# A decoder layer on one core: stores moved over two stage seams, and the last three pieces of the expert stage put in another order

### What is the reference?

```python
# per token: q, k, v, indexer and HGRN2 columns from one projection
q, k, v, qi, ki, wi, hq, hf, hi, hg = _project(h, w_in, idx_k_g, pos)      # k is also an output
a = _rmsnorm(attend(q, k, v, qi, wi, ki), attn_out_g)                      # sparse attention, samples over 2048 past keys
r, s_T = _hgrn2(hq, hf, hi, hg, lb, hg_out_g, s0)                          # gated linear recurrence
x = x + gt1 * (concat([a, r]) @ w_out)
h = _rmsnorm(x, norm2_g) * (1.0 + sc2) + sh2
x = x + gt2 * _moe(h, ...)                                                 # 16 SwiGLU experts, top-2 in the top group
y = _rmsnorm(x, final_g) * (1.0 + sc) + sh                                 # y_prompt, y_sample: the last outputs
```

### What was edited?

The two key stores move from the end of `front` to the start of the sync program of the prompt attention. The eight stores of the last sample pair move from the end of `sample_attention` into the sync program of `hgrn`, behind the loads of V and before those of the gain, the state and the gate; the buffer that they read (`ob`) moves to a place that lasts over the seam, and GpSimd's load of `att` moves behind its four operations on K. In `experts` the order of the three last pieces becomes last block but one, last block, samples; the samples' scale and shift are loaded once the last transposes of the loop are done (a count, `turned`, computed while routing), and VectorE no longer waits for them ahead of the last block but one.

```diff
 def hgrn(k):            # sync
             sp.dma_start(Q, t["hq"]).then_inc(s["zq"], 16)
-            sp.wait_ge(k.s_att, 16 * DB * HKV)
             sp.dma_start(V[:, 0:NT - 1, :], t["hv"][:, 0:NT - 1, :]).then_inc(s["zv"], 16)
             sp.dma_start(V[0:NS, NT - 1, :], t["hv"][0:NS, NT - 1, :]).then_inc(s["zv"], 16)
+            store_sample_out(sp, k, DB // 2 - 1)
             sp.dma_start(gn, t["hg_out_g"].broadcast_to([P, 512])).then_inc(s["gn"], 16)
...
                         # gpsimd
-            po.wait_ge(k.s_att, 16 * DB * HKV)
-            po.dma_start(A[0:NS, NT - 1, :], t["att"]).then_inc(s["ain"], 16)
             po.wait_ge(k.s_gates, 16)
             po.wait_ge(s["lbv"], 1)
             for h in range(GH):
                 po.tensor_scalar(K[:, h, :], F[:, h, :], noml[:, h:h + 1], oml[:, h:h + 1], ALU.mult, ALU.add).then_inc(s["k"], 1)
+            po.wait_ge(k.s_att, 16 * DB * HKV)
+            po.dma_start(A[0:NS, NT - 1, :], t["att"]).then_inc(s["ain"], 16)
             po.wait_ge(s["zv"], 64)
             expand(0)
...
+def store_columns(eng, k, sem, name, c0, w):
+    t, z = k.t, k.ar.view(O_Z, NT, NA)
+    a = t[name + "_prompt"]
...
+    eng.dma_start(a, z[:, 0:NT - 1, c0:c0 + w]).then_inc(sem, 16)
...
+    eng.dma_start(a, z[0:NS, NT - 1, c0:c0 + w]).then_inc(sem, 16)
...
 def front(k):           # sync
             sp.wait_ge(s["rkv"], 1)
-            store(sp, s["kout"], "k", KC, HKV * HD)
+            k.kout = s["kout"]
...
 def prompt_attention(k):  # sync
+            store_columns(sp, k, k.kout, "k", KC, HKV * HD)
             sp.dma_start(mb[NS:P, 0:PAST], mb[0:NS, 0:PAST]).then_inc(s["sel"], 16)
...
+def sample_out(k):
+    return k.ar.view(k.o_rope + 16, P)
+
+def store_sample_out(sp, k, pr):
+    ob, att = sample_out(k), k.t["att"]
+    sp.wait_ge(k.s_ob, pr + 1)
+    for j in range(2):
+        for g in range(HKV):
+            dst = att[(2 * pr + j) * DS:(2 * pr + j + 1) * DS, g * 2 * HD:(g + 1) * 2 * HD].rearrange("q (g d) -> g q d", d=HD)
+            sp.dma_start(dst, ob[j * HD + 16 * g:j * HD + 16 * g + 16, (g % 2) * HD:(g % 2 + 1) * HD]).then_inc(k.s_att, 16)
...
 def sample_attention(k):  # sync
-                sp.wait_ge(s["ob"], pr + 1)
-                for j in range(2):
-                    for g in range(HKV):
...
+                if pr < NPR - 1:
+                    store_sample_out(sp, k, pr)
...
 def route(k):           # vector
+            ch.mark(ts(ar.view(R_NU + 4, 1, p=1, dt=I32), tot, 1.0, None, ALU.add))
...
 def experts(k):         # sync
-            sp.wait_ge(s["end"], 1)
+            turned = sp.value_load(ar.view(R_NU + 4, 1, p=1, dt=I32), min_val=A_TOT // P + 1, max_val=NP + 1)
+            sp.wait_ge(s["t"], turned)
             for dst, col in ((sc_s, 7), (sh_s, 6)):
...
                         # scalar
             spreads(before, rows[:, bass.ds(place, 1), :].rearrange("p o d -> p (o d)"))
+            place = act.value_load(ar.view(R_NU + 3, 1, p=1, dt=I32), min_val=0, max_val=1)
+            spreads(count, rows[:, bass.ds(place, 1), :].rearrange("p o d -> p (o d)"))
             act.wait_ge(s["xs"], 16)
-            squares(count, x_s, NS)
-            place = act.value_load(ar.view(R_NU + 3, 1, p=1, dt=I32), min_val=0, max_val=1)
-            act.wait_ge(s["f"], count * 16)
-            squares(count + 1, rows[:, bass.ds(place, 1), :].rearrange("p o d -> p (o d)"), P)
+            squares(count + 1, x_s, NS)
...
                         # vector
-            ve.sem_inc(s["end"], 1)
+            finish(before, rows[:, bass.ds(place, 1), :].rearrange("p o d -> p (o d)"))
             ve.wait_ge(s["ns"], 32)
             ve.scalar_tensor_tensor(sc_s, sc_s, 1.0, fg[0:NS], ALU.add, ALU.mult).then_inc(s["scale"], 1)
-            finish(before, rows[:, bass.ds(place, 1), :].rearrange("p o d -> p (o d)"))
+            place = ve.value_load(ar.view(R_NU + 3, 1, p=1, dt=I32), min_val=0, max_val=1)
+            finish(count, rows[:, bass.ds(place, 1), :].rearrange("p o d -> p (o d)"))
             ve.wait_ge(s["scale"], 2)
-            normed(count, x_s, sc_s, out_s, NS)
-            ve.wait_ge(s["fc"], count * STEPS + STEPS)
+            normed(count + 1, x_s, sc_s, out_s, NS)
+            ve.wait_ge(s["fc"], count * STEPS + 2 * STEPS)
             ve.tensor_tensor(out_s, out_s, sh_s, ALU.add).then_inc(s["so"], 1)
-            place = ve.value_load(ar.view(R_NU + 3, 1, p=1, dt=I32), min_val=0, max_val=1)
-            x = rows[:, bass.ds(place, 1), :].rearrange("p o d -> p (o d)")
-            normed(count + 1, x, sc, x, P)
-            ve.wait_ge(s["fc"], count * STEPS + 2 * STEPS)
-            ve.tensor_tensor(x, x, sh, ALU.add).then_inc(s["fo"], 1)
```

More of the change, by code:

```diff
@@ L135, in __init__ @@
         self.s_mod = nc.alloc_semaphore("modulated")
+        self.s_ob = nc.alloc_semaphore("sample_out")
         self.s_att = nc.alloc_semaphore("att_rows")
@@ L995, in projection_groups @@
     return sources, groups
+def store_columns(eng, k, sem, name, c0, w):
+    t, z = k.t, k.ar.view(O_Z, NT, NA)
+    a = t[name + "_prompt"]
+    a = a.rearrange("a b (i p) h d -> p (a b i) (h d)", p=P) if len(a.shape) == 5 else a.rearrange("a b (i p) d -> p (a b i) d", p=P)
+    eng.dma_start(a, z[:, 0:NT - 1, c0:c0 + w]).then_inc(sem, 16)
+    a = t[name + "_sample"]
+    a = a.rearrange("a b s h d -> (a b s) (h d)") if len(a.shape) == 5 else a.rearrange("a b s d -> (a b s) d")
+    eng.dma_start(a, z[0:NS, NT - 1, c0:c0 + w]).then_inc(sem, 16)
 def front(k):
@@ L1085, in store @@
     def store(eng, sem, name, c0, w):
[L1086 to L1091, removed]
+        store_columns(eng, k, sem, name, c0, w)
     with nc.Block() as block:
@@ L1862, in sample_attention @@
     kTn = ar.view(o, 2, NS); o += 2 * NS
-    ob = ar.view(o, P); o += P
+    ob = sample_out(k)
     low = ar.view(o, DB // 2, 5); o += 20
@@ L1869, in sample_attention @@
     rsel = ar.view(O_Z + 3 * 4096, DB, NS)
-    names = "qr ch qt qc kn knc zero mbn kt0 kt1 ktc0 ktc1 lg mm lc e ptt ptc pv rd ob".split()
+    names = "qr ch qt qc kn knc zero mbn kt0 kt1 ktc0 ktc1 lg mm lc e ptt ptc pv rd".split()
     s = {n: k.sem("sa_" + n) for n in names}
-    s["out0"] = k.s_att
+    s["out0"], s["ob"] = k.s_att, k.s_ob
     s_k, s_v = ([k.sem(f"sa_{n}{b}") for b in range(4)] for n in ("kc", "vc"))
@@ L1899, in _ @@
                     sp.dma_start(ar.view(O_HF, GH, T), t["hf"]).then_inc(k.s_gates, 16)
-                sp.wait_ge(s["ob"], pr + 1)
-                for j in range(2):
-                    for g in range(HKV):
-                        dst = t["att"][(2 * pr + j) * DS:(2 * pr + j + 1) * DS, g * 2 * HD:(g + 1) * 2 * HD].rearrange("q (g d) -> g q d", d=HD)
-                        sp.dma_start(dst, ob[j * HD + 16 * g:j * HD + 16 * g + 16, (g % 2) * HD:(g % 2 + 1) * HD]).then_inc(s["out0"], 16)
+                if pr < NPR - 1:
+                    store_sample_out(sp, k, pr)
         @block.gpsimd
@@ L2651, in experts @@
     STEPS = 7
-    names = "t xt g u sg h ht htc y yc next yo gt f sqa sqb ms sd fc fo od st ns xs so os end scale".split()
+    names = "t xt g u sg h ht htc y yc next yo gt f sqa sqb ms sd fc fo od st ns xs so os scale".split()
     s = {n: k.sem("ex_" + n) for n in names}
```

### What did one profiled run look like?

One profiled execution on the slowest core, in us unless ns is written; L12 is line 12 of the kernel. 1 busy time (PEld: TensorE's weight loads), 2 busy tenths in 40 slices (PEclk: granted clock), 3 DMA queues, 4 the chain that ended last, 5 costly groups with the idle time before them and its releaser, 6 DMA issues. The chain is left out here.

```text
span 1679.0 us, 23114 instructions
## 1 busy us (share of the span) xinstructions
PE 1491.6 (89%) x8428; PEld 779.8 (46%) x8429; DVE 884.0 (53%) x2104; ACT 449.6 (27%) x917; POOL 229.6 (14%) x210
## 2 busy tenths in 40 slices
PE   4998999999999989998979989814999999999991
PEld 3764434555644457775546744412333333333330
DVE  2224469999999955444327716863233323333323
ACT  4113451321111144552335532210022222112221
POOL 0001001110000000001131610101122222222221
PEclk9999999999999999999989999956999999999995
DMA  9213112542434250007666266509999999999983
GB/s 353 71 51 90 52 51 76 175 142 78 138 134 143 83 206 1 1 1 324 248 230 246 66 198 195 191 17 335 386 377 381 381 380 379 385 387 379 380 304 88
DMA packets 136609, 340.08 MB, mean 203 GB/s; under 512 B 15777, under 2 KB 26297, under 8 KB 133882
## 3 DMA queue, kind: packets, MB, share of 16 engines
q1 hardware_dynamic: 114714, 234.74, 39.0%
q0 software_dynamic: 21792, 103.95, 17.6%
HBM read 288.35 MB, written 49.78 MB: 201 GB/s over the span
## 5 line engine op out<-in xcount | busy, mean ns | idle before, releaser
L2787 PE MATMUL banks<-arena 128*64 x1008 | 438.8, 595 | 5.0 <-issue 3.3
L2788 PE MATMUL banks<-arena 128*64 128x512 f32 x1008 | 438.9, 595 | 0.0
L1220 PE MATMUL banks<-arena 128*128 128x512 f32 (+2 forms) x896 | 346.5, 544 | 0.9 <-ACT arena L1349 0.9
L2787 PEld LDWEIGHTS banks<-arena 128*64 128x64 f32 x1008 | 136.7, 137 | 282.1 <-issue 282.1
L1506 DVE TENSOR_SCALAR_CACHE_REDUCE arena<-arena 128x384 uint8<-128x384 f32 (+3 forms) x224 | 246.0, 1142 | 3.4
L1220 PEld LDWEIGHTS banks<-arena 128*128 128x128 f32 x896 | 168.6, 191 | 167.6 <-issue 121.3
L2875 DVE TENSOR_TENSOR arena<-arena,banks 128x256 f32<-128x256 f32 x42 | 15.8, 417 | 262.9 <-PE banks L2788 262.9
L2788 PEld LDWEIGHTS banks<-arena 128*64 128x64 f32 x1008 | 136.7, 137 | 0.0
L2838 ACT ACT_TABLE_LOAD x20 | 25.7, 1283 | 281.1 <-PE banks L2788 243.7
L1781 DVE CUSTOM_DVE_ANT_0 arena<-banks,arena 128x512 f32<-128x512 f32 (+3 forms) x96 | 51.5, 575 | 78.8 <-PE banks L1716 78.7
L1739 PEld LDWEIGHTS banks<-arena 128*128 128x128 f32 x576 | 68.0, 192 | 23.5 <-ACT arena L1836 17.8
(11 more groups left out here) (442 smaller groups left out, 1969.8 us busy)
## 6 DMA issues: line engine op xcount, KB each, us to landing
arena<-in_w SPq DMA_DIRECT2D x63, 2048.0 KB, 23.1
arena<-in_ada_w SPq DMA_DIRECT2D x12, 2048.0 KB, 8.1
arena<-in_w_in SPq DMA_DIRECT2D x6, 2048.0 KB, 8.6
arena<-in_ada_final_w SPq DMA_DIRECT2D x4, 2048.0 KB, 8.1
arena<-in_x_prompt SPq DMA_DIRECT2D x4, 1024.0 KB, 8.6
arena<-in_x_prompt SPq DMA_DIRECT2D x8, 512.0 KB, 4.7
tmp_yslot<-arena POOLq DMA_DIRECT2D x8, 512.0 KB, 5.2
tmp_h<-arena POOLq DMA_DIRECT2D x8, 512.0 KB, 3.2
```

Of the source, the lines that this page charges most:

```text
L1220: ins = pe.matmul(ps[0:m, ring[n] % 2, 0:cols], lhs(a), rhs(a), start=(a == 0), stop=(a == KD - 1))
L2787: pe.matmul(ps[0:HP, bank, :], x[:, 0:HP], Wt[:, bass.ds(at, 1), off:off + width].rearrange("p o a -> p (o a)"), **kw)
L2788: return pe.matmul(ps[HP:P, bank, :], x[:, HP:P], Wt[:, u, off:off + width], **kw)
```

### How fast was the old version?

| what | value |
|---|---|
| median of 3 runs | 1685.67 us (1681.84 to 1688.9) |
| the profiled execution's own time | 1680.76 us |
| its span in the profile | 1679.0 us |
| TensorE matmul busy | 1491.6 us, 89% of the span |
| VectorE busy | 884.0 us, 53% |
| ScalarE busy | 449.6 us, 27% |
| GpSimd busy | 229.6 us, 14% |
| HBM | 288.35 MB read, 49.78 MB written |

### What was predicted before the run?

Each change was taken to lie on the path that sets the end, as a stage starts only after the slowest engine leaves the one before. 1.3 + 4.6 + 4.3 = 10.2 us, taken as 9.7: 1676 us, range 1671 to 1683.

### Faster or slower?

Change in run time: -0.64%.

The change makes the kernel faster: 1672.74 us against 1684.79 us (medians of four runs each, side by side), ratio 0.9936 with a 95% interval of 0.9911 to 0.9960. By the ratio that is about 10.8 us, with 6.7 to 15.0 us in the interval; the medians themselves lie 12.05 us apart. The profiled execution of the change has a span of 1671.6 us, against 1679.0 us before.

The account below looks back on a forecast made before the run.

Parts of the forecast that it names:

- First seam: After the projection stage: the two key stores, issued last by the sync engine, give back about 1.3 us once moved behind it.
- Second seam: After sample attention: moving the last eight stores behind the seam, where TensorE idled 6.74 us, gives back about 4.6 us.
- Nothing back: Recurrence stage: state and gate loads queued behind the stores land about 30 us in, needed some 36 us in; no loss.
- The end: End of the expert stage: samples' store at about 1665.3 us replaces a last store at 1669.54 us, a gain of 4.3 us.
- The side it did not take: Recurrence: late state and gate loads turn the seam's gain into some 5 us loss, late gather; about 1690 us; slower 0.04.

### Why was the prediction right in its sum and wrong in two of its terms?

The time fell by about 10.8 us (ratio 0.9936, interval 0.9911 to 0.9960), where 9.7 us were forecast. The main cause is the end of the expert stage: GpSimd's last store of prompt rows goes out 8.25 us sooner after the loop, and the end of the span follows that store. About two thirds of the gain is this end. With the new end alone the kernel took 0.9960 of the time before (0.9944 to 0.9975); with the moved stores alone 0.9983 (0.9969 to 0.9996). The forecast came out close by luck: two errors of about 3 to 4 us went opposite ways.

**First seam (between the projection stage and the prompt attention): right.** The forecast said that the key stores, issued last in the projection stage, give back 1.3 us. From ScalarE's last operation to TensorE's first of the next stage it was 3.96 to 3.97 us with them and 2.58 to 2.59 us without, in all ten traces.

**Second seam (between the sample attention and the recurrence): right in the mechanism, a little low.** The forecast took 4.6 us for the eight stores issued between VectorE's last operation and the seam; its own rows give 4.86 us for them (868.42 to 873.28). The seam was 6.23 us with them and 0.87 us without: 5.4 us.

**"Nothing back" in the recurrence: wrong.** The forecast looked for a give-back in the state and gate loads, which now queue behind the stores, and argued rightly that they still come in time: the last of them landed 31.5 us into the stage (31.7 us before), the products with the state began 39.5 us into it as before, and TensorE waited for no load after the change. But the stage itself lasted 133.9 to 134.6 us in the runs with a short seam, and 131.1 to 131.8 us in the four traces with the old one, 2.7 us longer on average. So only about half of the second seam's gain was kept.

What is shown: TensorE is as busy, but does its work at half clock for longer. All of the loss comes from the start of the 64 products of eight columns each, which work the state into the samples: from there to TensorE's first operation of the next stage it was 91.5 us before and 95.0 us after. Some 3 to 4 us into these products the granted clock falls to 0.5 (the lower of its two levels, 1.2 GHz). In the 31 us from their start the mean clock was 0.83 before and 0.73 after, that is 10.5 us at half clock against 16.8 us; half of the 6.3 us is 3.1 us of lost work. The Trainium skill, "TensorE: Matmul & The Clock Gate" (Part 1), says that the throttled state is the default and that activity releases it. The trace of before does not bear that out here if activity is TensorE's busy time: between 918.0 and 928.5 us it was busy 10.03 of 10.5 us at a granted clock of 0.51.

What makes the stretch longer stays open. Putting the idle time back at the seam (5.61 us) left the stage long, at 136.05 us, and so did putting the stores behind the loads with the seam short, at 134.19 us. So neither the missing idle time alone nor the order of the loads alone is the cause. Both put back together, and GpSimd's work in its old order, were not tried. In ten traces the half clock lasted longer the earlier it began within the products (10.2 to 10.4 us when 4.0 to 4.2 us after their start, 17.0 us when 3.0 to 3.4 us, 20.4 us when 1.6 us), which says where to look and not why.

**The end: 8.3 us and not 4.3.** The step that failed is the choice of what sets the end. The forecast had the last block's store at 1661.5 us and the samples' at 1665.3 us; they went out at 1662.16 and 1665.93 us, so the path up to the stores was right. It then set the samples' store, as the later one, against the old last store at 1669.54 us. But the end of the span does not follow the later store. It comes 9.4 to 9.5 us after GpSimd's last indirect store, with either order: 1669.54 to 1679.0 us before, 1662.16 to 1671.6 us after. The direct store on the sync engine, 3.8 us later, still ends inside that time. With the samples' norm taken out of the end altogether, so that the sync engine stored 17.6 us before the end, nothing was gained: 27.65 us from the loop's end against 27.2 to 27.7 us in the five other traces with the whole new end. So the right difference is that of the prompt's last store to the loop's end, 26.24 us before and 17.99 us after: 8.25 us. What fills the 9.4 us behind the store the profile does not show.

The gain at the end has two halves that overlap. The new order alone gave 6.0 us in the trace and 0.9964 in time (0.9948 to 0.9979), the early load of scale and shift alone 6.2 us and 0.9970 (0.9955 to 0.9984). Either removes VectorE's idle time ahead of the last block but one. With both, the scale is out of the way of the last block's gather: its rows were in use 5.15 us after the issue with the early load, and 7.57 us with the scale loads in flight. The load of the samples' rows shows the same: it landed in 3.2 to 3.7 us in the seven traces with the early load, and in 6.4 to 7.0 us in the three with the scale loads issued just ahead of it. The Trainium skill, "DMA: Bandwidth & Descriptors" (SWDGE vs HWDGE vs iDMA), says that a DMA engine takes turns between the queues that GpSimd and the sync engine feed; the 2.4 us of the gather agree with it.

**The side it did not take.** The fear that the queued loads turn the seam into a loss did not come true. The eight stores did take longer to issue there, 8.38 us behind the loads of Q and V against 4.83 us in the sample attention, but the loads behind them were there before TensorE asked for them.

### What carries over to other kernels?

At a program's end, count from each engine's last DMA to the end of the span in the trace before, and compare the stores that bind; the later store on another queue may not be the one that ends the program, even where the profile's chain of waits ends with it. When work is moved over a seam, look at the granted clock of the stage that now starts sooner: here about half of that seam's gain went there, while every wait looked as expected. Loads for the last step are better issued ahead of the loop's end: here they took VectorE's wait away, and the last gather was in use about 2 us sooner.

### What did the runs show of the hardware?

- From the issue of the last indirect store on GpSimd to the end of the span it took 9.41 to 9.49 us, in all ten traces; such a store was seen to land in as little as 3.3 us inside the loop. A direct store on the sync engine, issued 5.7 us before the end, did not set it.
- During the same 64 products of eight columns the clock fell to half, for about 10 us in one setting and 17 us in another (20 us in one run), with TensorE fed the same instructions in the same order.
- Eight small stores on the sync engine took 4.83 us to issue in the sample attention, 8.38 us when the loads of Q and V had been issued just ahead of them, and 5.34 us behind the last gate load.
